# Softmax division ahead of the transposes, operand moves ahead of the pair barrier, and a later place for some products, in a two-layer streaming encoder

## The chip, the cores and the metric

One core of one Trainium2 chip runs the whole program. The metric is the device time of one execution in microseconds (us), lower is better.

## The reference

Two trunk layers over 1024 prompt frames and 64 sample frames, all in fp32. Layer 0 has two head groups: A (softmax over the own chunk and eight past chunks, with a learned position bias) and B (stick-breaking attention over the whole past). Layer 1 has C (multi-head latent attention with compressed keys, softmax over the whole past) and D (grouped queries over a short window, with a sink per head). After each mixer stands a feed-forward block with a short convolution. The part that the change rearranges is the softmax with its product:

```
def softmax_attend(q, k, v, bias, mask, scale, sink=None):
    s = jnp.einsum('...qgrd,...kgd->...grqk', q, k, preferred_element_type=jnp.float32) * scale + bias
    s = jnp.where(mask, s, NEG_INF)
    ...
        p = jax.nn.softmax(s, axis=-1)
    return jnp.einsum('...grqk,...kgd->...qgrd', p.astype(v.dtype), v)
```

B has no division: its weights are `exp(log_beta + later)`, a running sum of logarithms.

## The kernel before, in words

The stages run one after the other: norm and first projections, four pairs of heads of A, four of B, the rest of the output projection, feed-forward 0, the input projections of layer 1, four pairs of C, four of D, output projection, feed-forward 1, final norm. The code is written engine by engine: each engine (TensorE = PE, VectorE = DVE, ScalarE = ACT, GpSimd = POOL, and SP for loads) has its own list of instructions, executed in order, and semaphores tie them together. There is no planner; the order is the order of the calls in the loops over `step`.

A pair is worked on in 18 units: nine query tiles (eight of 128 frames and one of 64), two heads each. For a unit PE makes the scores (`pe_scores`, L638), DVE takes bias and maximum (`ve_front`: L887 and L891 in A, L895 and L897 in C, L887 and L893 in D), ACT takes the exponential and its row sum (`sc_weights`, L785 in A and D, L781 in C), PE transposes the weights into PSUM (`pe_turn`, L660), ACT or DVE copies them back to SBUF (`read_turned`, L796), and PE multiplies them with the values (`pe_out`, L681). A step of a loop takes the next unit's scores, a share of the next pair's projections (`project` or `products`, L295 in A and B, L287 in C) and the transposes of the present unit. In D and in the last pair of B the projections are those of the output (L1324), whose results DVE adds to `x` (L1358). The projection has one PSUM bank, `pot`; a result leaves it on ACT (L332) or DVE (L333, and L339 to L342 for the rotated part) before the next one starts. In A and C the products with the values of a tile stand one tile behind its scores.

The division of A, C and D is done behind the product. DVE inverts the row sums and spreads them on a diagonal (`ve_diagonal`, L931 and L936), PE multiplies that with ones (L673), so that every lane of PSUM holds its query's factor, ACT copies the factors to SBUF (L762), and DVE multiplies the output with them (`ve_keep`, L946). The next tile's L673 waits until that has been kept.

B (class `Sticks`) has 26 items of at most 512 keys instead of units; DVE's running sum is L1210 and its subtraction L1215, ACT has L1151, L1158, L1160 and L1167, the scores are L1068, the transposes L1087, the values L1100.

Each pair starts with a barrier (`open`, L518 and L519): every engine drains and waits for the three others. Behind it the new pair's operands are moved from the places where the projection left them to those that scores read: `move_scalar` (L364, in C L361 and L362), `move_vector` (L375, in C L371 and L372). PE waits for both. POOL splits the weights of A and B's projections (L315, after ACT's L309), and stores keys and values.

Of the kernel before, what the change touches and what calls it, by code (L numbers as in the profile page):

```python
# [17 lines left out]
P = 128  # L18
# [208 lines left out]
class Stream:  # L227
# [129 lines left out]
    def move_scalar(self, e, p):  # L357
        m = self.m
        self.wait_left(e, p, len(self.results))
# [6 lines left out]
    def move_vector(self, e, p):  # L366
        m = self.m
        self.wait_left(e, p, len(self.results))
# [34 lines left out]
class Attend:  # L403
# [7 lines left out]
    def __init__(self, nc, mem, kind, otile, io, stream=None, first=0):  # L411
# [18 lines left out]
        self.inv, self.diagonal, self.spread = sem("inverse"), sem("inverse_diagonal"), sem("inverse_spread")  # L430
# [142 lines left out]
    def units(self, e, j, more):  # L573

        for step in range(-1, UNITS):
# [88 lines left out]
    def pe_out(self, e, j, t, more):  # L664
# [22 lines left out]
    def scalar(self, e, j, more):  # L687
        m, kind, st = self.m, self.kind, self.stream
        self.open(e, j)
        if st:  # L690
            st.move_scalar(e, j + self.p0)
        else:
            e.activation(m.q[:, :], m.o[:, bass.ds(j + self.otile, 1), :], ACT.Copy).then_inc(self.qcopied, 1)
        if more:
            st.wait_moved(e, j + self.p0)
        for step in range(-1, UNITS + 2):
            self.leave_next(e, "s", j, step, more)
            splits = Stream.BY_TILE if kind == "A" else Stream.SPLITS
            if more and not st.latent and step in splits:
                st.split_high(e, j + self.p0, splits[step])  # L700
            if kind == "B":
# [6 lines left out]
            else:  # L708
                self.sc_weights(e, j, step + 1)
# [43 lines left out]
    def sc_output(self, e, j, t):  # L753
# [4 lines left out]
        if self.kind == "B":  # L758
            m.apart(e)
            e.activation(m.o[:, bass.ds(j + self.otile, 1), q0:q0 + nq], m.po[:, 0:nq], ACT.Copy).then_inc(self.kept, 1)  # L760
        else:
            e.activation(m.spread[:, 0:nq], m.po[:, P:P + nq], ACT.Copy).then_inc(self.spread, 1)  # L762
# [68 lines left out]
    def vector(self, e, j, more):  # L831
        m, kind, st = self.m, self.kind, self.stream
        self.open(e, j)
        if st:
            if kind != "C":
                e.wait_ge(m.cache_in, (j + self.p0) * 32 + 32)
            st.move_vector(e, j + self.p0)
# [10 lines left out]
        for step in range(-1, UNITS + 2):  # L848
            self.leave_next(e, "v", j, step, more)
            if not more and self.tail and step <= UNITS:  # L850
                self.tail.leave(e, j if kind == "D" else 0, step)
# [5 lines left out]
            elif kind == "C":  # L857
                self.ve_front(e, j, step + 1)
            else:
                if step == -1:  # L860
                    self.ve_front(e, j, 0)
                self.ve_front(e, j, step + 2)
            if step == -1:
                self.read_v(e, "v", j)
            if kind != "B":
                if step % 2 and 0 < step < UNITS:
                    self.ve_diagonal(e, j, step // 2)
                if step >= 3 and step % 2:
                    self.ve_keep(e, j, (step - 3) // 2)
# [51 lines left out]
    def ve_diagonal(self, e, j, t):  # L921

        m, kind = self.m, self.kind
        nq, s8 = self.nq(2 * t), (2 * t) % 8
        total = m.rowsum[0:nq, s8:s8 + 2]
        per = 2 if kind == "D" else 1
        e.wait_ge(self.probs, j * UNITS + 2 * t + 2)
        if kind == "D":
            e.tensor_tensor(total, total, m.esink[0:nq, s8:s8 + 2], ALU.add).then_inc(self.inv, 1)
            e.wait_ge(self.inv, j * per * NQT + per * t + 1)  # L930
        e.reciprocal(total, total).then_inc(self.inv, 1)  # L931
        e.wait_ge(self.inv, j * per * NQT + per * t + per)
        if t:
# [1299 lines left out]
```

## Time and profile before

| | |
|---|---|
| median of 3 runs | 3321.75 us (3313.51 to 3333.32) |
| profiled execution | 3322.09 us, its span 3320.5 us |
| busy in the span | PE 3052.3 (92%), DVE 1766.5 (53%), ACT 953.4 (29%), POOL 630.9 (19%) |
| mean granted TensorE clock | 0.969 |

Busy time of PE is the union of its matmuls' modelled durations, which overlap; how long a group holds PE is read from one start to the next. "Idle before" of a row is time in which its engine had nothing to do, with the instruction that released it.

### The profile page before, as it was taken

How to read it: one execution, taken by the hardware profiler on the slowest of the kernel's cores; microseconds unless marked ns; L12 is line 12 of the kernel's file. 1: busy time of each engine (PE TensorE's matmuls, PEld its weight loads, DVE VectorE, ACT ScalarE, POOL GpSimd, SP SyncE). 2: the span in 40 equal slices, each digit the busy share in tenths (PEclk: the TensorE clock that was granted, in tenths of full speed). 3: DMA queues.
4: the chain of work that ended last, by engine and by line, in shares of the span. 5: the costliest groups of instructions: out<-in, count | busy, mean ns of one | idle time of the engine just before them, and what ended most of it. 6: DMA issues, size and time to landing. Idle time of an engine off the chain costs nothing. (4 is left out here: it accounts for less than half of the span.)

```text
span 3320.5 us, 49778 instructions
## 1 busy us (share of the span) xinstructions
PE 3052.3 (92%) x17728; PEld 2597.0 (78%) x17728; DVE 1766.5 (53%) x3274; ACT 953.4 (29%) x2161; POOL 630.9 (19%) x352
## 2 busy tenths in 40 slices
PE   5888888889899999999999979988989999999997
PEld 4777777765699999999966545555569999999996
DVE  4333367774575555556541444545547655556555
ACT  3333367763321111111110124345432111111111
POOL 2111111100232332322300000000023222323320
PEclk8999999999999999999999999989999999999998
DMA  2111111000111111111011100000011111111111
GB/s 91 36 40 39 39 48 36 29 27 26 39 58 46 46 41 44 46 45 46 26 44 38 33 17 8 6 4 20 28 42 52 45 46 39 45 45 44 43 35 54
DMA packets 52790, 127.50 MB, mean 38 GB/s; under 512 B 11760, under 2 KB 19968, under 8 KB 52640
## 3 DMA queue, kind: packets, MB, share of 16 engines
q1 hardware_dynamic: 44160, 108.33, 10.2%
q0 software_dynamic: 5312, 16.80, 1.5%
q8 instruction: 118, 1.93, 0.2%
q10 hardware_dynamic: 3168, 0.18, 0.1%
q14 instruction: 32, 0.26, 0.0%
HBM read 111.52 MB, written 13.76 MB: 38 GB/s over the span
## 5 line engine op out<-in xcount | busy, mean ns | idle before, releaser
L1450 PE MATMUL ps<-hh,wh 128*128 128x384 f32 (+1 forms) x2112 | 697.5, 330 | 30.8 <-POOL wl L1571 17.7
L1450 PE MATMUL ps<-hl,wh 128*128 128x384 f32 (+1 forms) x2112 | 696.1, 330 | 0.0
L1450 PE MATMUL ps<-hh,wl 128*128 128x384 f32 (+1 forms) x2112 | 695.5, 329 | 0.0
L1571 POOL TENSOR_TENSOR wl<-raw,wh 128x1024 fp32r<-128x1024 f32 x132 | 382.4, 2897 | 1014.0 <-ACT wh L1505 1014.0
L1450 PEld LDWEIGHTS ps<-hh,wh 128*128 128x128 f32 x2112 | 400.0, 189 | 35.9 <-POOL wl L1571 18.8
L1450 PEld LDWEIGHTS ps<-hh,wl 128*128 128x128 f32 x2112 | 400.2, 190 | 0.0
L1450 PEld LDWEIGHTS ps<-hl,wh 128*128 128x128 f32 x2112 | 398.7, 189 | 0.4
L1505 ACT ACTIVATE wh<-raw 128x1024 fp32r<-128x1024 f32 x132 | 138.6, 1050 | 428.3 <-PE pot L1471 295.8
L295 PE MATMUL pot<-hh_mix,wh_mix 128*128 128x384 f32 (+1 forms) x576 | 210.3, 365 | 41.8 <-ACT q_next L332 15.9
L1515 ACT ACTIVATE tail<-u 128x2 f32<-128x2 f32 x88 | 17.9, 203 | 713.3 <-DVE u L1625 713.3
L1643 DVE SCALAR_TENSOR_TENSOR gates<-u,par,gates 128x1090 f32<-128x1090 f32 x88 | 203.9, 2317 | 3.1
L295 PE MATMUL pot<-hl_mix,wh_mix 128*128 128x384 f32 (+1 forms) x576 | 194.1, 337 | 0.0
L295 PE MATMUL pot<-hh_mix,wl_mix 128*128 128x384 f32 (+1 forms) x576 | 193.6, 336 | 0.0
L1471 PE MATMUL pst<-gh,wh 128*128 128x322 f32 (+1 forms) x528 | 175.5, 332 | 14.5 <-DVE x L1658 14.5
L1658 DVE TENSOR_TENSOR x<-pst,x 128x384 f32<-128x384 f32 (+1 forms) x264 | 139.6, 535 | 92.6 <-PE pst L1471 90.8
L1277 PE MATMUL ps<-hn,w 128*128 128x384 f32 (+1 forms) x576 | 178.5, 471 | 4.6 <-DVE hn L136 4.6
L1471 PE MATMUL pst<-gl,wh 128*128 128x322 f32 (+1 forms) x528 | 173.7, 329 | 0.0
L1471 PE MATMUL pst<-gh,wl 128*128 128x322 f32 (+1 forms) x528 | 173.3, 328 | 0.0
L1624 DVE TENSOR_TENSOR u<-ps,rms_ffn 128x256 f32<-128x256 f32 x88 | 37.4, 425 | 244.8 <-PE ps L1450 244.7
L1277 PEld LDWEIGHTS ps<-hn,w 128*128 128x128 f32 x576 | 109.3, 190 | 73.2 <-issue 4.1
L295 PEld LDWEIGHTS pot<-hh_mix,wh_mix 128*128 128x128 f32 x576 | 112.9, 196 | 66.0 <-issue 30.7
L1622 DVE TENSOR_TENSOR u<-ps,rms_ffn 128x384 f32<-128x384 f32 x176 | 96.9, 552 | 122.2 <-PE ps L1450 122.1
(270 smaller groups left out, 5781.8 us busy)
## 6 DMA issues: line engine op xcount, KB each, us to landing
raw<-in_ffn_w SPq DMA_DIRECT2D x132, 512.0 KB, 3.2
w<-in_w SPq DMA_DIRECT2D x64, 256.0 KB, 2.6
w<-in_w SPq DMA_DIRECT2D x12, 512.0 KB, 3.6
w<-in_w_out SPq DMA_DIRECT2D x16, 256.0 KB, 2.7
strip<-in_bias POOLq DMA_DIRECT2D x5, 640.0 KB, 4.1
x<-in_x SPq DMA_DIRECT2D x4, 768.0 KB, 9.1
out_y<-x SPq DMA_DIRECT2D x2, 1536.0 KB, 6.3
out_bv<-vt POOLq DMA_DIRECT2D x4, 512.0 KB, 3.0
```

What stands on the lines that cost most here:

```text
L295: mm = e.matmul(m.pnext[:, 0:b - a], y[:, half % 3, at], x[:, k, a:b], start=start, stop=last and y is m.wl)
L1277: mm = e.matmul(m.ps[pb][:, off:off + b - a], m.w[:, unit % self.ring, k * P:(k + 1) * P], self.moving(k, a, b), start=k == 0, stop=k == K ...
L1450: mm = e.matmul(bank[:, 0:b - a], w[:, n % 3, k * P:(k + 1) * P], x[:, k, a:b], start=k == 0 and first, stop=k == KT - 1 and w is m.wl)
L1471: mm = e.matmul(bank[:, 0:b - a], w[:, n % 3, col:col + P], x[:, 2 * par + k, a:b], start=k == 0 and first, stop=k == 1 and w is m.wl)
L1505: e.activation(m.wh[:, s, :], m.raw[:, s, :], ACT.Copy).then_inc(self.high, 1)
L1515: e.activation(m.tail[:, g % 2, 2 * tile, :], row[:, SEQ:SEQ + 2], ACT.Copy)
L1571: e.tensor_tensor(m.wl[:, n % 3, :], m.raw[:, n % 3, :], m.wh[:, n % 3, :].bitcast(F32), ALU.subtract).then_inc(self.low, 1)
L1622: e.tensor_tensor(row[:, 2 + a:2 + b], bank[:, 0:b - a], rms[:, 0:b - a], ALU.mult).then_inc(self.left, 1)
L1624: e.tensor_tensor(row[:, 2 + a:2 + SEQ], bank[:, 0:SEQ - a], rms[:, 0:SEQ - a], ALU.mult)
L1643: e.scalar_tensor_tensor(out[:, :], row[:, 2:T + 2], w(2), out[:, :], ALU.mult, ALU.add).then_inc(self.conv, 1)
L1658: e.tensor_tensor(m.x[:, mt, a:b], bank[:, 0:b - a], m.x[:, mt, a:b], ALU.add).then_inc(self.banks_free, 1)
```

## The change

Four things, all in the order and the kind of work of A, B, C and D; the feed-forward blocks, the projections and the loads stay.

1. Division: `ve_scale` multiplies the weights of a unit in place, in SBUF, by the inverse of their row sum, ahead of the transposes. `pe_turn` waits for that (`scaled`) instead of for the exponential. The diagonal, its product with ones, the copy of the factors and the multiplication of the output go; ACT copies the output from PSUM as it already does in B.
2. Order within a step: on DVE `ve_scale` and `ve_front` stand ahead of the departure of the projection's result, on ACT the exponential does.
3. Moves: the operands of the next pair are moved in step 18 of A and C and steps 26 and 27 of B, before the barrier, once the last scores of the pair are made.
4. Places: in C the second share of the projection stands ahead of the values and the transposes of the step. In B the values come one step later on PE, and the copies out of PSUM one step later on ACT and DVE.

```diff
     def move_vector(self, e, p):
         m = self.m
-        self.wait_left(e, p, len(self.results))
+        self.wait_left(e, p, 9 if self.latent else 6)
+        if not self.latent:
+            e.wait_ge(m.cache_in, p * 32 + 32)
...
             if step >= 0 or more:
                 self.project(e, j, step, more, 0)
+                self.project(e, j, step, more, 1)
             if step >= 2 and step % 2 == 0:
                 self.pe_out(e, j, step // 2 - 1, more)
             if step >= 0:
                 self.pe_turn(e, j, step)
-            if step >= 0 or more:
-                self.project(e, j, step, more, 1)
...
     def pe_turn(self, e, j, u):
         m, nq = self.m, self.nq(u)
-        e.wait_ge(self.probs, j * UNITS + u + 1)
+        e.wait_ge(self.scaled, j * UNITS + u + 1)
...
-        if self.kind != "B":
-            e.wait_ge(self.diagonal, j * NQT + t + 1)
-            m.apart(e)
-            for h in range(2):
-                e.matmul(m.po[HEAD * h:HEAD * h + HEAD, P:P + nq], m.ones[0:nq, 0:HEAD], m.diag[0:nq, h, 0:nq],
-                         start=True, stop=True, skip_group_check=True)
...
     def scalar(self, e, j, more):
...
-        if st:
-            st.move_scalar(e, j + self.p0)
-        else:
+        if not st:
             e.activation(m.q[:, :], m.o[:, bass.ds(j + self.otile, 1), :], ACT.Copy).then_inc(self.qcopied, 1)
...
         for step in range(-1, UNITS + 2):
+            if kind != "B":
+                self.sc_weights(e, j, step + 1)
             self.leave_next(e, "s", j, step, more)
...
+            if more and step == UNITS:
+                e.wait_ge(self.scores, j * UNITS + UNITS)
+                st.move_scalar(e, j + self.p0 + 1)
...
     def vector(self, e, j, more):
...
-            self.leave_next(e, "v", j, step, more)
-            if not more and self.tail and step <= UNITS:
-                self.tail.leave(e, j if kind == "D" else 0, step)
...
             elif kind == "C":
+                self.ve_scale(e, j, step)
                 self.ve_front(e, j, step + 1)
             else:
+                self.ve_scale(e, j, step)
                 if step == -1:
                     self.ve_front(e, j, 0)
                 self.ve_front(e, j, step + 2)
+            self.leave_next(e, "v", j, step, more)
+            if more and step == UNITS:
+                e.wait_ge(self.scores, j * UNITS + UNITS)
+                if kind == "A":
+                    e.wait_ge(self.kv_out, j * 64 + 64)
+                st.move_vector(e, j + self.p0 + 1)
+            if not more and self.tail and step <= UNITS:
+                self.tail.leave(e, j if kind == "D" else 0, step)
...
-                if step % 2 and 0 < step < UNITS:
-                    self.ve_diagonal(e, j, step // 2)
-                if step >= 3 and step % 2:
-                    self.ve_keep(e, j, (step - 3) // 2)
...
+    def ve_scale(self, e, j, u):
+
+        if not 0 <= u < UNITS:
+            return
         m, kind = self.m, self.kind
+        nq, w, s8 = self.nq(u), self.keys(u)[1] - self.keys(u)[0], u % 8
+        total = m.rowsum[0:nq, s8:s8 + 1]
+        wk = self.wk(u)[0:nq, 0:w]
         per = 2 if kind == "D" else 1
+        e.wait_ge(self.probs, j * UNITS + u + 1)
         if kind == "D":
+            e.tensor_tensor(total, total, m.esink[0:nq, s8:s8 + 1], ALU.add).then_inc(self.inv, 1)
+            e.wait_ge(self.inv, j * per * UNITS + per * u + 1)
         e.reciprocal(total, total).then_inc(self.inv, 1)
+        e.wait_ge(self.inv, j * per * UNITS + per * u + per)
+        e.tensor_scalar(wk, wk, total, None, ALU.mult).then_inc(self.scaled, 1)
...
-            if s - 3 in self.ends:
-                self.pe_out(e, j, self.ends[s - 3], more)
+            if s - 4 in self.ends:
+                self.pe_out(e, j, self.ends[s - 4], more)
...
         if 0 <= i < self.per and self.use_by[4 + i] == who:
+            if self.items[i][0]:
+                e.wait_ge(self.out, j * NQT + self.items[i][0])
             self.read_turned(e, who, j, 4 + i, more)
...
+            if more and s == self.per:
+                e.wait_ge(self.scores, j * self.per + self.per)
+                st.move_scalar(e, j + self.p0 + 1)
...
-            self.read_item(e, "s", j, s - 2, more)
-            if s - 4 in self.ends:
-                self.sc_output(e, j, self.ends[s - 4])
+            self.read_item(e, "s", j, s - 3, more)
+            if s - 5 in self.ends:
+                self.sc_output(e, j, self.ends[s - 5])
...
+            if more and s == self.per + 1:
+                e.wait_ge(self.scores, j * self.per + self.per)
+                e.wait_ge(self.kv_out, j * 64 + 64)
+                st.move_vector(e, j + self.p0 + 1)
```

Three places in the engines' lists. The first is PE in a pair of A, from the transposes of tile 4's second head to the values of that tile (L660, L638, L673, L681 before; L661, L639, L676 now). Before:

```order
L660 MATMUL pst<-ident,wk 128x128 [waits A_turned_read_by_vector,A_probs,A_turned_read_by_scalar]
L660 MATMUL pst<-ident,wk 128x128 x3
L623 REGISTER_ALU
L638 MATMUL ps<-k,q 128x512 [waits A_front]
L638 MATMUL ps<-k,q 128x512
L638 MATMUL ps<-k,q 128x128 x2
L670 REGISTER_ALU [waits A_output_kept]
L673 MATMUL po<-over,ones 64x128 [waits A_inverse_diagonal]
L673 MATMUL po<-over,ones 64x128
```

Now:

```order
L661 MATMUL pst<-ident,wk 128x128 [waits A_turned_read_by_vector,A_scaled,A_turned_read_by_scalar]
L661 MATMUL pst<-ident,wk 128x128 x3
L624 REGISTER_ALU
L639 MATMUL ps<-k,q 128x512 [waits A_front]
L639 MATMUL ps<-k,q 128x512
L639 MATMUL ps<-k,q 128x128 x2
L669 REGISTER_ALU
L512 REGISTER_ALU [waits A_output_kept]
```

The two products with ones and their wait are gone, and the transposes wait for the scaled weights. The second place is DVE in the same pair, around the departure of a key projection's result (L333). Before:

```order
L333 COPY k_next<-pot 128x384 [waits projected0]
L880 REGISTER_ALU
L514 REGISTER_ALU [waits A_scores]
L887 ISA wk,mx<-ps,strip 128x640 [waits A_turned]
L887 ISA mx 128x1
L891 TENSOR_SCALAR negmax<-mx 128x1 [waits A_vector_part]
L931 RECIPROCAL rowsum<-rowsum 128x2 [waits A_probs]
L932 REGISTER_ALU
L936 TENSOR_SCALAR over<-ident,rowsum 128x128 [waits A_out,A_inverse]
L936 TENSOR_SCALAR over<-ident,rowsum 128x128
L946 ISA [waits A_out,A_inverse_spread]
L946 TENSOR_TENSOR o<-po,over 128x128
```

Now:

```order
L927 RECIPROCAL rowsum<-rowsum 128x1 [waits A_probs]
L929 TENSOR_SCALAR wk<-wk,rowsum 128x512 [waits A_inverse]
L873 REGISTER_ALU
L516 REGISTER_ALU [waits A_scores]
L880 ISA wk,mx<-ps,strip 128x640 [waits A_turned]
L880 ISA mx 128x1
L884 TENSOR_SCALAR negmax<-mx 128x1 [waits A_vector_part]
L328 REGISTER_ALU
L333 COPY k_next<-pot 128x384 [waits projected0]
```

The departure has moved behind the bias and maximum (L880 now), a scaling stands ahead of both, and the three instructions on diagonal and output are gone. The third place is DVE at the end of a pair of C, where the loop branches back. Before:

```order
L333 COPY hn<-pot 128x448 [waits projected1]
L946 ISA [waits C_out,C_inverse_spread]
L946 TENSOR_TENSOR o<-po,rms 128x64
L531 REGISTER_ALU
L531 COMPARE_AND_BRANCH
L371 COPY hn<-kn_next 64x1344 [waits pairs1_left_by_vector,pairs1_left_by_scalar,C_opened]
L372 COPY hn<-hn 32x1090
L371 COPY hn<-kn_next 64x1344
L372 COPY hn<-hn 32x1090
```

Now:

```order
L333 COPY hn<-pot 128x448 [waits projected1]
L261 ISA [waits C_scores]
L261 REGISTER_ALU [waits pairs1_left_by_scalar]
L373 COPY hn<-kn_next 64x1344 [waits pairs1_left_by_vector]
L374 COPY hn<-hn 32x1090
L373 COPY hn<-kn_next 64x1344
L374 COPY hn<-hn 32x1090
L533 REGISTER_ALU
L533 COMPARE_AND_BRANCH
```

The four copies of the move now come before the branch, and so before the barrier, and the multiplication of the last output is no longer DVE's.

## Rows read from the trace of the kernel before

**Rows 1.** Windows of pairs: us; PE, PEld, DVE, ACT, POOL busy; PEclk; DMA share, GB/s

```profile
186.00:266.70 80.70, 70.14 (x513) 59.21 (x513) 29.34 (x108) 30.57 (x80) 11.48 (x13) 0.96 0.13 41
266.70:349.80 83.10, 72.72 (x513) 61.43 (x513) 29.33 (x108) 30.57 (x80) 11.48 (x13) 0.92 0.12 39
...
518.20:605.40 87.20, 77.03 (x549) 62.31 (x549) 62.22 (x108) 63.18 (x143) 11.37 (x12) 0.98 0.11 34
...
2017.50:2094.60 77.10, 70.20 (x425) 42.81 (x425) 37.22 (x100) 29.75 (x75) 0.00 (x0) 0.93 0.03 9
```

**Rows 2.** PE's waits in the second pair of A: us, times, longest

```profile
PE ps L638 <- DVE negmax L891: 3.3, 3, 1.1
PE po L673 <- DVE o L946: 3.1, 3, 1.7
```

**Rows 3.** Groups of PE: the products of the diagonals

```profile
L673 PE MATMUL po<-rms,ones 128*64 128x128 f32 (+1 forms) x288 | 33.8, 292 | 1.5 <-DVE o L946 1.4
...
L673 PE MATMUL po<-over,ones 128*64 128x128 f32 (+1 forms) x144 | 15.9, 297 | 12.4 <-DVE o L946 12.4
```

**Rows 4.** Timeline of PE in the second pair of A: start, us, engine, line

```profile
206.91 0.44 PE L673 MATMUL po<-over,ones 128*64 128x128 f32 x4
207.18 0.27 PE L681 MATMUL po<-pt,vtok 128*64 128x128 f32 x1
```

**Rows 5.** Timeline of DVE and POOL, the same pair

```profile
219.37 0.56 DVE L333 COPY k_next<-pot 128x384 f32<-128x384 f32 x1 [4.62 <-PE pot L295]
...
220.96 1.58 DVE L936 TENSOR_SCALAR over<-ident,rowsum 128x128 f32<-128x128 f32 x2
...
221.00 1.27 POOL L315 TENSOR_TENSOR wl_mix<-w,wh_mix 128x512 fp32r<-128x512 f32 x1 [5.70 <-ACT wh_mix L309]
```

**Rows 6.** Timeline of POOL and ACT between the first two pairs of A

```profile
184.46 1.25 POOL L315 TENSOR_TENSOR wl_mix<-w,wh_mix 128x512 fp32r<-128x512 f32 x1 [6.37 <-ACT wh_mix L309]
...
186.54 1.11 ACT L364 ACTIVATE q<-q_next 128x1090 f32<-128x1090 f32 x1 [1.54 <-POOLq L518]
```

**Rows 7.** PE's waits in the second pair of B

```profile
PE pot L295 <- DVE k_next L333: 2.6, 2, 1.3
PE ps L1068 <- ACT q L364: 2.1, 1, 2.1
PE ps L1068 <- DVE wk L1215: 1.5, 3, 0.7
```

**Rows 8.** Timeline of DVE and PE between the first two pairs of C

```profile
2014.83 0.62 DVE L333 COPY hn<-pot 128x448 f32<-128x448 f32 x1 [1.72 <-PE pot L287]
...
2017.07 0.85 DVE L371 COPY hn<-kn_next 64x1344 f32<-64x1344 f32 x1 [0.65 <-POOLq L518]
...
2020.40 0.76 PE L638 MATMUL ps<-hn 96*128 96x128 f32 x2 [4.71 <-DVE hn L372]
```

**Rows 9.** Timeline in the last pair of C, units of 896 and 1024 keys

```profile
2212.52 0.98 PE L660 MATMUL pst<-ident,wk 128*128 128x128 f32 x7
...
2218.41 1.23 DVE L895 TENSOR_REDUCE mx<-ps 128x1 f32<-128x1024 f32 x1 [0.22 <-PE ps L648]
...
2219.86 1.11 ACT L781 ACTIVATE wk<-ps,negmax 128x1024 f32<-128x1024 f32 x1 [1.20 <-DVE negmax L897]
...
2220.48 1.09 PE L660 MATMUL pst<-ident,wk 128*128 128x128 f32 x8
```

**Rows 10.** Groups of DVE: nearest kinds to the scaling and its reciprocal

```profile
L1639 DVE TENSOR_SCALAR gates<-u,par 128x1090 f32<-128x1090 f32 x88 | 76.4, 868 | 4.2
...
L936 DVE TENSOR_SCALAR rms<-ident,rowsum 128x128 f32<-128x128 f32 x144 | 34.1, 279 | 7.6 <-PE po L681 2.2
...
L931 DVE RECIPROCAL rowsum<-rowsum 128x2 f32<-128x2 f32 (+1 forms) x108 | 17.0, 158 | 4.2 <-ACT wk L781 3.0
```

**Rows 11.** PE's waits in the second pair of D and in the second of C

```profile
PE pot L1324 <- DVE x L1358: 1.9, 3, 0.6
...
PE pot L287 <- DVE hn L342: 1.4, 2, 0.7
```

More of the change, by code:

```diff
@@ L429, in __init__ @@
         self.out, self.kept = sem("out"), sem("output_kept")
-        self.inv, self.diagonal, self.spread = sem("inverse"), sem("inverse_diagonal"), sem("inverse_spread")
+        self.inv, self.scaled = sem("inverse"), sem("scaled")
         self.qcopied = sem("q_copied")
@@ L757, in sc_output @@
         e.wait_ge(self.out, j * NQT + t + 1)
[L758 to L762, printed above, removed]
+        m.apart(e)
+        e.activation(m.o[:, bass.ds(j + self.otile, 1), q0:q0 + nq], m.po[:, 0:nq], ACT.Copy).then_inc(self.kept, 1)
     def sc_weights(self, e, j, u):
@@ L919, in ve_sticks @@
         e.tensor_tensor(wk, self.m.ps[u % 2][0:nq, 0:w], wk, ALU.subtract).then_inc(self.mid, 1)
-    def ve_diagonal(self, e, j, t):
+    def ve_scale(self, e, j, u):
+        if not 0 <= u < UNITS:
+            return
         m, kind = self.m, self.kind
-        nq, s8 = self.nq(2 * t), (2 * t) % 8
-        total = m.rowsum[0:nq, s8:s8 + 2]
+        nq, w, s8 = self.nq(u), self.keys(u)[1] - self.keys(u)[0], u % 8
+        total = m.rowsum[0:nq, s8:s8 + 1]
+        wk = self.wk(u)[0:nq, 0:w]
         per = 2 if kind == "D" else 1
-        e.wait_ge(self.probs, j * UNITS + 2 * t + 2)
+        e.wait_ge(self.probs, j * UNITS + u + 1)
         if kind == "D":
-            e.tensor_tensor(total, total, m.esink[0:nq, s8:s8 + 2], ALU.add).then_inc(self.inv, 1)
-            e.wait_ge(self.inv, j * per * NQT + per * t + 1)
+            e.tensor_tensor(total, total, m.esink[0:nq, s8:s8 + 1], ALU.add).then_inc(self.inv, 1)
+            e.wait_ge(self.inv, j * per * UNITS + per * u + 1)
         e.reciprocal(total, total).then_inc(self.inv, 1)
-        e.wait_ge(self.inv, j * per * NQT + per * t + per)
-        if t:
-            e.wait_ge(self.out, j * NQT + t)
-        for h in range(2):
-            ins = e.tensor_scalar(m.diag[0:nq, h, 0:nq], m.ident[0:nq, 0:nq], total[:, h:h + 1], None, ALU.mult)
-        ins.then_inc(self.diagonal, 1)
-    def ve_keep(self, e, j, t):
-        m = self.m
-        nq, q0 = self.nq(2 * t), self.qcol(2 * t)
-        e.wait_ge(self.out, j * NQT + t + 1)
-        e.wait_ge(self.spread, j * NQT + t + 1)
-        m.apart(e)
-        e.tensor_tensor(m.o[:, bass.ds(j + self.otile, 1), q0:q0 + nq].rearrange("p a c -> p (a c)"), m.po[:, 0:nq],
-                        m.spread[:, 0:nq], ALU.mult).then_inc(self.kept, 1)
+        e.wait_ge(self.inv, j * per * UNITS + per * u + per)
+        e.tensor_scalar(wk, wk, total, None, ALU.mult).then_inc(self.scaled, 1)
     def gpsimd(self, e, j, more):
@@ L1041, in tensor @@
         st.wait_moved(e, j + self.p0)
-        for s in range(-2, self.per + 3):
+        for s in range(-2, self.per + 4):
             if s % 2 == 0 and s + 2 < self.per:
@@ L1122, in scalar @@
         self.open(e, j)
-        st.move_scalar(e, j + self.p0)
         if more:
             st.wait_moved(e, j + self.p0)
-        for s in range(-2, self.per + 5):
+        for s in range(-2, self.per + 6):
             if more:
@@ L1171, in vector @@
         self.open(e, j)
-        e.wait_ge(m.cache_in, (j + self.p0) * 32 + 32)
-        st.move_vector(e, j + self.p0)
         if more:
             st.wait_moved(e, j + self.p0)
-        for s in range(-2, self.per + 5):
+        for s in range(-2, self.per + 6):
             if more:
@@ L1185, in vector @@
                 self.read_v(e, "v", j)
-            self.read_item(e, "v", j, s - 2, more)
+            self.read_item(e, "v", j, s - 3, more)
     def ve_cap(self, e, j, i):
@@ L1891, in _ @@
                     st.first(e, "s")
+                    st.move_scalar(e, 0)
                     a.pairs(e, a.scalar)
```

10 lines of the change are left out of this document (4 added, 6 removed).

## The prediction

> **What bounds the kernel now.** I read the views in this order: the page's shares, the windows of single pairs, the waits and groups of TensorE (PE), then the timelines at the places that the change touches. PE is busy for 92% of the span and VectorE (DVE) for 53%, so time goes only where PE issues less, waits less or runs at a higher clock. The feed-forward blocks are not touched; the change acts on the 16 pairs. The windows show what can be had there [rows 1]: the second pair of A takes 80.70 us with 70.14 of PE, the second of C 77.10 with 70.20. Some ten and seven us of a pair are PE's waits. In A most of them sit on the scores' wait for DVE's maximum and on the diagonals' wait for the kept output [rows 2]. The clock column matters as well: the third pair of A does the same work as the second, at 0.92 of the granted clock against 0.96, with 72.72 us of PE against 70.14 [rows 1].
>
> The sum is made against the profiled execution, 3322.09 us with a span of 3320.5. It lies 0.3 us above the median of the three runs, so no correction is needed. Those runs lie 0.3% around their median; about 0.5%, 17 us, is what a measurement of this kernel can tell from no change.
>
> **The division, PE's part.** The products with ones are 288 rows in C and D and 144 in A [rows 3], four to a query tile: 108 tiles. Their modelled durations overlap; how long they hold PE is the step from the first of them at 206.91 to the first value product at 207.18, 0.27 us [rows 4]. That is 9.7 us in each of A, C and D. In A the last tile of a pair counts for nothing, since another engine holds the barrier there (below), which leaves 8.6.
>
> **The division, DVE's and ACT's part.** A unit now needs a reciprocal, 0.16 us, and a scaling in place. No row shows that scaling at its widths. The nearest are the diagonal, 0.279 us at 128 columns, and a tensor_scalar of 1090 columns, 0.868 [rows 10]; I take the line between them, 0.59 at 640 and 0.80 at 1024. It runs beside PE's projections and costs nothing as long as these last. In A the tight unit is the second head of a tile: DVE reaches its scaling only after it has read the first head's transposes, and PE has half a tile's projection to do meanwhile. I read about 0.7 us of slack there and let 0.3 us a pair come back. DVE loses two diagonals and a multiplication per tile in return, so its load hardly moves, and ACT's copy of the output replaces its copy of the factors.
>
> **The order on DVE in A.** At 219.37 DVE takes a key result out of the projection's bank after having waited 4.62 us for it, and the next bias and maximum is queued behind it [rows 5]. PE then waits for that maximum: 3.3 us in a pair, three times [rows 2]. With the departure behind it the maximum can start as soon as its transposes are done, so 3.0 us of a pair go. The wait for the kept output, 3.1 us [rows 2], goes too: it stood behind the same maximum, the reciprocals and the diagonals, while ACT's copy of the output stands behind an exponential only, a whole tile ahead of its use. Per pair 6.1, less the 0.3 from above, less 0.3 for a wait on transposed weights that a diagonal's 0.27 covered: 5.5, for four pairs 22.
>
> **The moves.** ACT's move of the queries takes 1.11 us behind the barrier of A [rows 6], DVE's four copies in C hold PE for 4.71 [rows 8]. Ahead of the barrier they run beside PE's last transposes and values. In A, POOL's last subtraction ends at 185.71 and ACT is released by POOL only at 186.54 [rows 6]; the barrier stays there and the 1.1 us of the move are all that goes, at four boundaries (three inside A, one to B): 4.4. In B I take the same 1.1 of the 2.1 [rows 7] at three: 3.3. ACT's move stands ahead of the last exponential there, which is queued behind it for 1.1 us; the values of the tile before cover that on PE. DVE's move stands ahead of the last copy out of PSUM, whose transposes come later still. In C the copies now start at the departure of the last result, 2014.83 plus 0.62 [rows 8]. The first of four begins at 2017.07 and PE at 2020.40, so they last 3.3; with the 0.6 that the barrier took before the first copy PE can start near 2019.4 instead of 2020.40, and the transposes that moved behind the projection save 0.3 more: 1.3 at three boundaries, 3.9.
>
> **C and D, the rest.** In C the wait for departures (1.4 us of the rotated part [rows 11]) should go, since values and transposes now lie between two projections: 4.0 over three pairs. Against that stands a longer chain, since DVE's next maximum queues behind the scaling, which waits for ACT. At 1024 keys maximum, exponential, reciprocal and scaling are 1.23 + 1.11 + 0.16 + 0.80 [rows 9, 10], with handoffs about 4 us a unit. In the last pair of C, without projections, PE needs 7.96 us for two such units (2212.52 to 2220.48 [rows 9]). That is level, so I give 3 us back there and 1 in the others. C: 9.7 + 4.0 - 4.0 = 9.7. In D the departure of the output projection now queues behind a scaling and a maximum; PE already waits for it 1.9 us a pair [rows 11]. I bound what is added between 0 and 2.5 us a pair, take 1.2, and get 9.7 - 4.8 = 4.9.
>
> **B.** Its copies out of PSUM stood in the step of the transposes they read, so DVE and ACT ran in step with PE. One step later the departures (2.6 us a pair) and the subtraction (1.5) need not hold PE [rows 7]. The added wait on the previous tile's values holds only an engine that has a step in hand. I take 4.0 for three pairs and 5.0 for the last: 17. The bounds are 0 (the running sums bind) and 28 (every wait goes).
>
> **The clock.** The granted share is a mean over stretches at 2.4 GHz and at 1.2. Lost full-speed time is the rest of the share by the window's length: 3.2 and 6.6 us in the two pairs of A, 1.7 in that of B, 5.4 in that of C [rows 1]. Between the two pairs of A, 3.4 us more of it made 2.6 us more of PE, 0.75 for one. For all pairs of A, B and C the loss is 2 x (3.2 + 6.6) + 4 x 1.7 + 4 x 5.4 = 48. What PE did before a fall was to wait, so I expect shorter waits to save 0.4 of it: 48 x 0.4 x 0.75 = 14. The bounds are 0 and 36.
>
> **Sum.** 8.6 + 22 + 4.4 + 3.3 + 3.9 + 9.7 + 4.9 + 17 + 14 = 87.8. 3322.1 - 87.8 gives **3234 us**.
>
> **A rule against it.** One diagonal pair of DVE lasted 1.58 us at 220.96 instead of about 0.48, while POOL's subtraction ran from 221.00 for 1.27 [rows 5]. As a mechanism: a scaling that meets a subtraction is late by some 1.1 us. A pair of A has six subtractions; if each met a scaling without slack, 4 x 6 x 1.1 = 26 us would come back and the time would be 3260. The Trainium skill ("SBUF — State Buffer", section "Who interferes with whom") says that a VectorE op in a two-port mode and a GpSimd op take a shared port pair in turns, the loser waiting for the whole instruction. By that rule, and the trace agrees with it here, the new scalings are exposed to it. I give it little, because the subtractions follow ACT's splits at even steps, where DVE should be past its scaling.
>
> **The rivals.** *Only the direct part counts.* The running sums bind B, departures bind D, the clock falls behind every barrier as before: 87.8 - 17 - 4.9 - 14 leaves 52, so 3270. For it: in B's pair of 87.2 us DVE and ACT are busy 62 and 63 [rows 1], with handoffs between them. *The scaling becomes PE's wait (slower).* If transposes in A, C and D wait for the whole division, the price is 18 reciprocals (2.8 us) and 18 scalings a pair (8.7 in A, 9.6 in C, 6.2 in D), with D's addition of the sinks priced like the reciprocal: four pairs each make 143 us. Against 88 saved the time is 3377. It decides from 62% of the division exposed, that is when the projections between two transposes are shorter than the chain. It would show first in D and in the last pair of C. Against it: PE has half a tile of projections or a unit's scores between two transposes. *Level.* About that share exposed, 3310 to 3338. *The clock stays up.* Most dips vanish, 3205.
>
> **How the numbers follow.** Chances: my sum 0.60 (3210 to 3258), only the direct part 0.17, the port 0.08, clock 0.04, level 0.05, slower 0.06. The first four are faster by over 0.5% (below 3305): 0.89. The range leaves out the ends: 3200 to 3285.
>
> **What would show it.** No products with ones. A quarter of each part comes off the windows of rows 1: A's second pair near 72 us, B's near 82, C's near 73. In A the waits for maximum and kept output are gone and a barrier's gap is under 2 us; in C it is near 3.4. Wrong would be: transposes that wait for the scaling, D's waits on departures grown by more than 2.4 us a pair, B pairs still at 87.

## The result, and the profile after

The changed kernel takes 3383.28 us (median of four runs) against 3317.63 before: 1.019 times the time, 95% interval 1.016 to 1.022. It is slower by 1.9%, where 3234 us had been forecast. One of the four runs took 6093.17 us, for a reason that nothing on record shows, and the ratio leaves it out. The profiled execution took 3384.64 us, 62.6 more than that of before.

The stretches from PE's first scores of one class to its first scores of the next show at once that most of the loss has one place:

| stretch | before, us | changed, us | difference | forecast |
|---|---|---|---|---|
| A, four pairs | 327.5 | 285.9 | -41.6 | -41 |
| B to C's first scores | 1512.2 | 1497.4 | -14.8 | -22 |
| C, four pairs | 286.8 | 388.1 | **+101.2** | -20 |
| D and all behind it | 1089.2 | 1108.1 | +18.9 | -5 |

(The forecast of a row is its terms of the sum, with the 14 us of the clock shared out by the lost time that each stage had.) The first scores of A and of B, before and then after the change:

```profile
104.77 0.58 PE L638 MATMUL ps<-k,q 64*128 64x128 f32 x2 [4.11 <-ACT q L364]
432.23 0.58 PE L1068 MATMUL ps<-k,q 64*128 64x128 f32 x2 [3.08 <-ACT q L364]
```

```profile
103.59 0.46 PE L639 MATMUL ps<-k,q 64*128 64x128 f32 x3 [3.95 <-ACTq L520]
389.46 0.49 PE L1050 MATMUL ps<-k,q 64*128 64x128 f32 x4 [2.62 <-ACTq L520]
```

Single pairs are given from one barrier of DVE to the next. Where a pair of one class follows another of the same class, that comes to the same. Between A and B it does not: DVE now reaches the barrier 8.5 us ahead of PE's first scores of B instead of 2.1, and by DVE's barriers A would seem to gain 48 us and B 8. The windows of single pairs after the change, in the order of A's second pair, B's second and third, C's second and last, and D's second; the columns are the stretch, its length, each engine's busy time with its instructions, and the granted clock:

```profile
core 0: us, PE busy (x) PEld busy (x) DVE busy (x) ACT busy (x) POOL busy (x), PEclk, DMA share, GB/s
166.67:237.76 71.09, 66.97 (x478) 57.17 (x479) 31.27 (x109) 30.16 (x80) 11.76 (x14) 0.95 0.15 46
...
472.00:555.20 83.20, 75.51 (x550) 60.98 (x550) 63.36 (x108) 63.26 (x142) 11.72 (x12) 1.00 0.11 35
555.10:639.03 83.93, 76.83 (x549) 62.06 (x549) 63.11 (x107) 63.12 (x142) 11.73 (x12) 0.98 0.10 32
...
1994.23:2106.89 112.66, 83.69 (x389) 49.13 (x389) 41.51 (x100) 30.30 (x75) 0.00 (x0) 0.83 0.02 6
...
2216.39:2270.00 53.61, 45.06 (x324) 29.01 (x324) 33.95 (x87) 25.57 (x66) 0.00 (x0) 0.97 0.02 6
...
2315.50:2359.22 43.72, 33.57 (x186) 18.89 (x187) 24.49 (x115) 21.46 (x84) 1.26 (x2) 0.96 0.07 18
```

A's second pair has fallen from 80.7 us to 71.1 (the third, 83.1 before, took 71.3), B's from 87 to 83 or 84 [rows 1]. The last pair of C, which streams no projection of a next pair, has fallen too, to 53.6. The three pairs of C that do stream have risen from 77 [rows 1] to 112 us (the first to 112.5, the third to 109.5), and in the second PE is *busier* there: 83.69 us for 70.20, with fewer matmuls (389 for 425), at a granted clock of 0.83 instead of 0.93. So two things came together: waits, and matmuls at the lower clock. PE's waits in the second pair of C (us in total, times, the longest):

```profile
PE pot L287 <- DVE hn L342: 8.2, 3, 2.8
PE pot L287 <- ACT kn_next L332: 6.0, 2, 3.3
PE pot L287 <- ACT qn_next L332: 3.4, 2, 2.0
PE ps L639 <- POOLq L520: 2.6, 1, 2.6
PE pot L287 <- ACT hn L332: 2.3, 1, 2.3
PE pot L287 <- DVE hn L333: 2.1, 1, 2.1
PE pot L287 <- DVE kn_next L333: 1.9, 1, 1.9
PE pot L287 <- DVE qn_next L333: 1.4, 1, 1.4
...
PE pst L661 <- DVE wk L929: 0.2, 1, 0.2
```

Seven of these groups are waits of the projection for its one bank, `pot`, to be emptied: eleven handovers, 25.3 us in a pair. Before, four handovers made 1.9 us, 1.4 of them the rotated part's [rows 11]. The transposes' wait for the scaling, on which the forecast's slower rival rested, is 0.2 us. One handover in the order of time, first on DVE, then on PE:

```profile
2040.58 0.16 DVE L927 RECIPROCAL rowsum<-rowsum 128x1 f32<-128x1 f32 x1 [0.95 <-ACT wk L775]
2040.78 0.55 DVE L929 TENSOR_SCALAR wk<-wk,rowsum 128x640 f32<-128x640 f32 x1
2041.24 0.82 DVE L888 TENSOR_REDUCE mx<-ps 128x1 f32<-128x640 f32 x1
2042.10 0.15 DVE L890 TENSOR_SCALAR negmax<-mx 128x1 f32<-128x1 f32 x1
2042.19 0.49 DVE L339 TENSOR_TENSOR ropes<-pot,rot 64x322 f32<-64x322 f32 x1
...
2043.23 0.49 DVE L342 TENSOR_TENSOR hn<-ropes 64x322 f32<-64x322 f32 x1
```

```profile
2038.79 0.43 PE L287 MATMUL pot<-cq,w 128*128 128x322 f32 x1
2039.06 0.60 PE L661 MATMUL pst<-ident,wk 128*128 128x128 f32 x4
2039.50 1.25 PE L639 MATMUL ps<-hn 96*128 96x512 f32 x4
2040.67 0.33 PE L649 MATMUL ps<-causal,ones 128*64 128x64 f32 x2
2043.77 1.86 PE L287 MATMUL pot<-ckv,w 128*128 128x448 f32 x2 [2.76 <-DVE hn L342]
```

The product was complete at 2039.2. Its departure (L339 to L342) began only at 2042.19, because the reciprocal, the scaling and the maximum of the *next* scores stand ahead of it on DVE, and those scores (2039.50, 2040.67) stand ahead of the next product on PE. PE could do nothing but wait for a chain that it had itself started. The Trainium skill ("PSUM — Partial Sum Buffer", section "Engine vs sequencer instructions") says that the queues of ScalarE, VectorE and GpSimdE are strict FIFO; this trace agrees: a departure 3 us overdue did not pass the work in front of it.

In D the same shows on a smaller scale. Of the second pair of D:

```profile
PE pot L1312 <- DVE x L1346: 6.2, 5, 1.5
```

That was 1.9 us before [rows 11]. In A the waits for maximum and kept output [rows 2] are gone:

```profile
PE ps L639 <- POOLq L520: 2.3, 1, 2.3
PE po L676 <- ACT o L790: 1.4, 2, 0.8
...
```

### The profile page after: what moved, and what is told of

It is laid out like the page before. It is cut to its first block and busy times, and to the rows that moved or that the text cites. A ratio compares the mean times of both kernels' runs of the same rounds, so it can differ in the third digit from the quotient of the medians.

```text
span 3383.1 us, 48802 instructions
## 1 busy us (share of the span) xinstructions
PE 3056.5 (90%) x17296; PEld 2586.4 (76%) x17296; DVE 1802.4 (53%) x3310; ACT 952.8 (28%) x2161; POOL 633.1 (19%) x352
## 5 line engine op out<-in xcount | busy, mean ns | idle before, releaser
L1438 PE MATMUL ps<-hh,wh 128*128 128x384 f32 (+1 forms) x2112 | 697.4, 330 | 29.6 <-POOL wl L1559 17.7
L1503 ACT ACTIVATE tail<-u 128x2 f32<-128x2 f32 x88 | 17.9, 203 | 713.3 <-DVE u L1613 713.3
L1459 PE MATMUL pst<-gh,wh 128*128 128x322 f32 (+1 forms) x528 | 175.6, 333 | 14.5 <-DVE x L1646 14.5
L1265 PEld LDWEIGHTS ps<-hn,w 128*128 128x128 f32 x576 | 109.2, 190 | 73.3 <-issue 4.3
```

Source lines behind the costliest of these rows:

```text
L1265: mm = e.matmul(m.ps[pb][:, off:off + b - a], m.w[:, unit % self.ring, k * P:(k + 1) * P], self.moving(k, a, b), start=k == 0, stop=k == K ...
L1438: mm = e.matmul(bank[:, 0:b - a], w[:, n % 3, k * P:(k + 1) * P], x[:, k, a:b], start=k == 0 and first, stop=k == KT - 1 and w is m.wl)
L1459: mm = e.matmul(bank[:, 0:b - a], w[:, n % 3, col:col + P], x[:, 2 * par + k, a:b], start=k == 0 and first, stop=k == 1 and w is m.wl)
L1503: e.activation(m.tail[:, g % 2, 2 * tile, :], row[:, SEQ:SEQ + 2], ACT.Copy)
```

## The experiments

The theory after the result (*order*): a departure that stands in a later step than the end of its product must not stand behind work on that step's scores. In A the step of both is the same (`leave_next` has a line of its own for A). In C, `share` lets result n end on PE one step before `leave_next` hands it out on ACT and DVE. The rivals: *scaling* (the chain maximum, exponential, scaling has become too long for a unit) and *places* (with both shares of the projection ahead of values and transposes the departure has no cover). Pair times are from barrier to barrier of DVE in each run's profile; a time "in one run" has no interval of its own.

**c_first.** Departures at the front of the step again, in C alone.

```diff
+            if kind == "C":
+                self.leave_next(e, "s", j, step, more)
             if kind != "B":
                 self.sc_weights(e, j, step + 1)
-            self.leave_next(e, "s", j, step, more)
+            if kind != "C":
+                self.leave_next(e, "s", j, step, more)
...
             elif kind == "C":
+                self.leave_next(e, "v", j, step, more)
                 self.ve_scale(e, j, step)
                 self.ve_front(e, j, step + 1)
...
-            self.leave_next(e, "v", j, step, more)
+            if kind != "C":
+                self.leave_next(e, "v", j, step, more)
```

> The changed kernel, with the departures of C's projection put back to the front of a step on DVE and ACT; all else stays. Theory (order): in C a product ends a step before its departure stands, and the departure now queues behind the maximum or the exponential of scores that PE issues just before it wants the bank; so the three streaming pairs of C fall from 112 us to about 75 (73 to 79), their clock rises from 0.85 to above 0.92, and the kernel takes some 3384 - 3 x 36 = 3276 us. Rival (scaling): the chain maximum, exponential, scaling is too long for a step, so the pairs stay above 105 us. Rival (places): both shares of the projection ahead of values and transposes leave the departure without cover, so they stay above 100.

3278.88 us, 0.988 of before (0.986 to 0.991). C's streaming pairs: 75.1, 72.8, 73.4 us, at a granted clock of 0.95 to 0.98. One part of edit 2, undone for one class, turns a loss of 1.9% into a gain of 1.2%. Scaling and places stayed in.

**c_early.** The new order stays, but C's departures stand in the step in which PE ends the product.

```diff
     def leave_next(self, e, who, j, step, more):
+        if self.kind == "C":
+            step += 1
...
```

(The reads of the turned values move ahead of the first departure, which would otherwise wait for itself.)

> The changed kernel, its order kept (scaling and maximum ahead of the departure), but in C the departure stands one step earlier, in the step in which PE ends the product. Theory (order): what hurts is only that the departure stands behind work on scores of a later step; C's streaming pairs take 71 to 76 us, the kernel 3255 to 3280. If the queue behind scaling and maximum as such is the cause (rival), the pairs stay above 90 us.

3271.21 us, 0.986 of before (0.984 to 0.989); pairs 74.9, 72.0, 71.7. PE's waits in the second, and its window:

```profile
PE ps L639 <- POOLq L520: 2.6, 1, 2.6
PE po L676 <- ACT o L792: 0.6, 1, 0.6
PE pot L287 <- DVE hn L342: 0.4, 1, 0.4
PE pst L661 <- DVE wk L931: 0.2, 1, 0.2
```

```profile
1956.71:2028.72 72.01, 67.82 (x389) 39.67 (x389) 41.85 (x100) 29.75 (x75) 0.00 (x0) 0.98 0.03 9
```

This balances the account of a pair. The departure waits fell from 25.3 to 0.4 us and PE's busy time from 83.69 to 67.82: 24.9 + 15.9 = 40.8, and the pair fell by 40.7. PE's 389 matmuls are the same, so the 15.9 us go with the lower clock (0.83 against 0.98). That they are the clock's alone is not shown: in before_c_order (below) PE is busy 6.0 us longer than before (76.19 for 70.20), where by the granted clocks (0.90 of 99.1 us, 0.93 of 77.1) only some 4.5 us of full-speed time were lost.

**c_noscale.** No scaling in C.

```diff
             elif kind == "C":
-                self.ve_scale(e, j, step)
                 self.ve_front(e, j, step + 1)
...
-        e.wait_ge(self.scaled, j * UNITS + u + 1)
+        e.wait_ge(self.probs if self.kind == "C" else self.scaled, j * UNITS + u + 1)
```

> The changed kernel without the reciprocal and the scaling of the weights in C (C's output is not divided), order and places as changed. Theory (order): DVE's and ACT's departures still wait for the next scores, so C's pairs stay at 104 to 113 us and the kernel at 3360 to 3385. Rival (scaling): the pairs fall below 85 us, the kernel to about 3290.

3383.99 us in one run; pairs 108.8, 112.4, 109.2. The rival *scaling* falls: with 18 reciprocals and scalings a pair gone, nothing is regained.

**c_part_back.** The second share of the projection behind the transposes again, order as changed.

```diff
                 self.project(e, j, step, more, 0)
-                self.project(e, j, step, more, 1)
             if step >= 2 and step % 2 == 0:
                 self.pe_out(e, j, step // 2 - 1, more)
             if step >= 0:
                 self.pe_turn(e, j, step)
+            if step >= 0 or more:
+                self.project(e, j, step, more, 1)
```

> The changed kernel with the second share of C's and the units' projection behind the transposes again, as before. Theory (order): the departure still queues behind work on the next scores, so C's streaming pairs stay at 108 to 116 us, the kernel at 3375 to 3395. Rival (places): they fall below 90 us, the kernel to about 3310.

3356.3 us in one run; pairs 101.1, 102.4, 102.1, between what the theory and what the rival had expected, as is the time. The new places are not the cause, but they make the wrong order some 10 us a pair dearer. The last results of a pair then no longer wait (18.1 us of departure waits for 25.3); why just those was not isolated.

**before_c_order.** The kernel before, with only C's departures put behind maximum and exponential.

```diff
+            if kind == "C":
+                self.sc_weights(e, j, step + 1)
             self.leave_next(e, "s", j, step, more)
...
-                self.sc_weights(e, j, step + 1)
+                if kind != "C":
+                    self.sc_weights(e, j, step + 1)
...
-            self.leave_next(e, "v", j, step, more)
+            if kind != "C":
+                self.leave_next(e, "v", j, step, more)
...
             elif kind == "C":
                 self.ve_front(e, j, step + 1)
+                self.leave_next(e, "v", j, step, more)
```

> The kernel before, with nothing but C's departures put behind the maximum (DVE) and the exponential (ACT). Theory (order): this alone costs what the change lost; C's streaming pairs rise from 77 us to 100 to 112, the kernel to 3390 to 3425. Rival (it takes the order together with the new places or the scaling): pairs below 85 us, the kernel below 3345.

3386.91 us in one run: one reordering in one class, with no scaling and no new place, costs as much as the whole change lost in the end. Pairs 98.3, 99.1, 98.7; they and the time lie just under their bands. PE's waits in the second:

```profile
PE pot L287 <- DVE hn L342: 6.1, 3, 2.7
PE pot L287 <- ACT kn_next L332: 6.0, 2, 3.3
PE ps L638 <- DVE hn L372: 4.7, 1, 4.7
PE pot L287 <- ACT qn_next L332: 3.4, 2, 2.0
PE pot L287 <- DVE qn_next L333: 1.3, 1, 1.3
PE pot L287 <- DVE kn_next L333: 1.1, 1, 1.1
```

The waits for departures are 17.9 us instead of 1.9, and the pair is 21.9 us longer than before: 1.4 us for each us waited.

**c_first_dve and c_first_act.** Only one engine's departures at the front again (one half of c_first's diff each).

> The changed kernel with only DVE's departures of C back at the front of a step; ACT's stay behind the exponential. Theory: TensorE's waits for DVE's departures, 13.6 us of a pair's 25.3, go, and those for ACT's, 11.7, stay; C's streaming pairs take 88 to 98 us, the kernel 3315 to 3345. Rival (one engine carries all of it): pairs under 80 or above 105 us.

> The changed kernel with only ACT's departures of C back at the front of a step; DVE's stay behind the maximum. Theory: the waits for ACT's departures, 11.7 us of 25.3, go; C's streaming pairs take 90 to 100 us, the kernel 3320 to 3350. Rival (one engine carries all of it): pairs under 80 or above 105 us.

c_first_dve: 3320.94 us in one run, pairs 91.5, 89.3, 88.5. c_first_act: 3332.61, pairs 94.2, 92.1, 91.9. Both engines carry it. Against the 72.0 of c_early, ACT's 11.7 us of waits cost 17.3 us and DVE's 13.6 cost 20.1: 1.5 us for each us waited. Both together cost 40.7 for 24.9, 1.6.

**cd_early.** c_early, and also the departures of the output projection (last pair of C, and D) one step earlier.

```diff
-            if not more and self.tail and step <= UNITS:
-                self.tail.leave(e, j if kind == "D" else 0, step)
+            if not more and self.tail and step < UNITS:
+                self.tail.leave(e, j if kind == "D" else 0, step + 1)
```

> The changed kernel with departures one step earlier in C, and also those of the output projection in the last pair of C and in D. Theory (order): C's streaming pairs stay at 71 to 75 us; D's pairs, 46 and 44 us with the changed order, fall below 42 and the last pair of C to 54 or less, since the bank is taken over ahead of the next scaling and maximum; the kernel takes 3271 - 4 x 3 - 2 = 3257 us (3248 to 3264). Rival: D is held by the longer chain with the scaling, not by its departures; D's pairs stay above 43 us, the kernel at 3268 to 3274.

**3257.76 us, 0.981 of before (0.980 to 0.982)**: faster than both kernels. D's pairs take 41.7, 40.4 and 39.0 us (before 41.9, 41.7, 40.3). In the second, as before the change, PE waits for departures 1.9 us in three places:

```profile
PE pot L1314 <- DVE x L1348: 1.9, 3, 0.6
```

The last pair of C took 57.1 us, not 54 or less: its part of the expectation was wrong, since PE waits for no departure there with the new order either. The saving stands in D.

The last four runs undo one edit each in this version, to size the other terms.

**a_order_back.** A's departures at the front of the step again.

```diff
+            if kind == "A" and step > -1:
+                self.leave_next(e, "s", j, step, more)
             if kind != "B":
                 self.sc_weights(e, j, step + 1)
...
+                if kind == "A":
+                    self.leave_next(e, "v", j, step, more)
                 self.ve_scale(e, j, step)
...
```

> The version with the departures healed in C and D (3258 us), with only A's departures back at the front of a step on DVE and ACT. Theory: in A the product ends in the step in which its departure stands, so there the new order is right; undone, TensorE waits for the maximum again (3.3 us a pair) and for the scaling that now stands behind the departure; A's pairs rise from 71.5 to 78 to 88 us, the kernel to 3285 to 3325. Rival (A's gain comes from the division alone): A's pairs stay below 74 us, the kernel below 3270.

3292.98 us, 0.992 of before (0.990 to 0.994). A's pairs take 79.7, 80.8, 82.1, 78.1 us for 72.0, 71.4, 71.9, 71.4: 34 us over four. Of the 40 us that A had gained in that version between first scores, 5 are left (322.6 us for 287.2; 327.5 before the change). The same order that ruins C carries A. PE's waits in the second pair:

```profile
PE pst L661 <- DVE wk L937: 5.5, 4, 1.5
PE po L676 <- ACT o L795: 2.8, 5, 0.8
...
PE ps L639 <- DVE negmax L892: 0.4, 2, 0.2
```

Here is the wait of the forecast's slower rival, transposes for the scaling, 5.5 us a pair. The maximum's wait that I expected back stays at 0.4.

**moves_back.** The operands' moves behind the barrier again, in A, B and C.

```diff
-        if not st:
+        if st:
+            st.move_scalar(e, j + self.p0)
+        else:
...
-            if more and step == UNITS:
-                e.wait_ge(self.scores, j * UNITS + UNITS)
-                st.move_scalar(e, j + self.p0 + 1)
...
```

> The version of 3258 us with the moves of all operands back behind the barrier. By the prediction's terms the moves are worth 4.4 + 3.3 + 3.9 = 11.6 us: 3269 (3265 to 3275). Rival (the gap also costs the clock behind it): 3278 or more. Rival (the barrier's own wait hides them): under 3262.

3268.39 us, 0.984 of before (0.982 to 0.985): 10.6 us more, where the terms said 11.6. The total fits, its parts do not. Between the first scores of the classes, the profile has A 0.3 us shorter (4.4 longer expected), B up to C 9.0 longer (3.3) and C 3.9 longer (3.9). Two executions of the same code of A differ by 1.3 us (285.9 in the changed kernel, 287.2 in cd_early), so the moves in A are worth at most about 1. In B the clock is part of it, as one rival had said: in the second pair (86.3 us for 83.2) PE waits only 0.8 us longer behind the barrier, but has a granted clock of 0.96 instead of 1.00 and is busy for 78.0 us instead of 75.6.

**b_places_back.** B's values and copies one step earlier again.

```diff
-            if s - 4 in self.ends:
-                self.pe_out(e, j, self.ends[s - 4], more)
+            if s - 3 in self.ends:
+                self.pe_out(e, j, self.ends[s - 3], more)
...
-            self.read_item(e, "v", j, s - 3, more)
+            self.read_item(e, "v", j, s - 2, more)
...
```

> The version of 3258 us with B's values and copies back where they were, one step earlier. By the prediction's term they are worth 17 us: 3275. By what B's pairs show (83 us for 87, of which 1.1 is the moves) they are worth 2 to 3 us a pair: 3265 to 3270. Rival (worth nothing, B's gain is the moves and the clock): 3256 to 3260.

3269.1 us, 0.986 of before (0.983 to 0.988). The first barrier of C stands 9.1 us later in the profile (1893.48 against 1884.41); pairs 2 and 3 take 86.1 and 87.3 us for 83.2 and 84.1. The places are worth 9 by the profiles and 11 by the medians, not 17.

**c_part_back2.** The diff of c_part_back, in this version.

> The version of 3258 us with the second share of the projection behind the transposes, as before. Theory: with the departures healed the values and transposes between two products are the departure's cover; without them C's streaming pairs rise from 73 to 75 to 79 us, the kernel to 3264 to 3277. Rival (the scores of the next unit are cover enough): pairs within 1 us of 73, the kernel 3255 to 3261.

3259.89 us, 0.982 of before (0.981 to 0.984), not to be told from cd_early by its time, as the rival had expected. C's streaming pairs take 75.6, 74.5, 74.4 us for 74.8, 72.0, 73.4. With healthy departures the new places are worth 1 to 2.5 us a pair in the profiles, less than I expected of them.

## Why the prediction was wrong

**The step that failed** is "C and D, the rest". It said that in C "the wait for departures (1.4 us of the rotated part [rows 11]) should go, since values and transposes now lie between two projections". They do lie there, but no departure could use that cover: DVE and ACT come to it one step later, behind the next scores' maximum and exponential. I had priced edit 2 in A, where product and departure share a step, and in D; in C I let only the next maximum queue behind the scaling, and did not ask in which step C's product ends. Instead of 4.0 us saved over three pairs, each of the three waits some 23 us more for its departures, and PE is busy 12 to 13 us longer at the lower clock: +101 us in C where -20 was forecast. The row that should have warned me was in [rows 11]: a departure that PE waits for at all, under the old order, has no slack to lend. Runs c_first and c_early show the step, before_c_order shows it without the rest of the change.

**D**, in the same part, had the mechanism, but size and bounds were wrong. I took 1.2 us a pair of added departure waits between 0 and 2.5; it was 4.3 (1.9 to 6.2). The sign named as a refutation, "grown by more than 2.4 us a pair", is what came.

**The clock** was forecast to give back 14 us, from shorter waits. In C it took some 16 us a pair, since the waits grew. The price of it came out near: c_early lost 1.4 us of full-speed time in its pair (0.02 of 72) and the changed kernel 19.2 (0.17 of 112.66), and 17.7 more of it made 15.9 more of PE, 0.9 for one where I had read 0.75.

**What was right.** A: 41 us forecast, 42 measured, and the waits for maximum and kept output are gone. It is not right term by term: a_order_back shows that the order saves a wait on the scaling rather than the maximum's, moves_back that the moves in A, priced at 4.4, are worth about nothing. The barrier of A holds 2.3 us, over the 2 that I named. All moves together: 11.6 forecast, 10.6 measured, in part by luck, since 9 of them fall in B, where 3.3 were priced. The barrier of C takes 2.6 us instead of 4.7 [rows 8], better than the 3.4 forecast. The direct parts of C: with the departures healed, its four pairs take 277.1 us for 286.8, 9.7 less (12.6 in c_early's profile), where 13.6 was forecast without the clock.

**B** was over-priced: 9 to 11 us for the places by b_places_back, not 17. I had expected the departures' wait (2.6 us a pair for the keys' results [rows 7], 3.8 for all) to go. It did not; in B's third pair after the change four of DVE's departures still hold PE:

```profile
PE pot L295 <- DVE k_next L333: 2.0, 2, 1.1
PE pot L295 <- DVE vt L333: 1.4, 1, 1.4
...
PE pot L295 <- DVE q_next L333: 0.8, 1, 0.8
```

In B too the departure stands in the step after its product's last share. What did shrink is the wait for the subtraction (1.5 to 0.6 us) and the gap at the barrier (2.1 to 1.2), and 1.4 us of idle time ahead of the values, for which the profile names no release, are gone. Subtraction and idle time come back in b_places_back.

**The rivals.** The slower one gave 3377 us, close to the result, for a reason that the run refutes: transposes that wait for the scaling (0.2 us in each streaming pair of C, 2.3 in the last, where 1 and 3 were allowed for). A number that comes near is no evidence for its mechanism. Of the port rival the mechanism came and the price did not: in each pair of A two of the 18 scalings met a subtraction of POOL. One of 256 columns took 1.13 us instead of 0.35, one of 512 columns 0.71 instead of 0.49. In the second pair:

```profile
187.00 1.28 POOL L315 TENSOR_TENSOR wl_mix<-w,wh_mix 128x512 fp32r<-128x512 f32 x1 [5.50 <-ACT wh_mix L309]
187.31 1.13 DVE L929 TENSOR_SCALAR wk<-wk,rowsum 128x256 f32<-128x256 f32 x1
```

The profile shows no wait of PE for a scaling in A, so these cost it nothing that can be seen there. That the subtractions come where DVE should be past its scaling, my reason for giving the rival little, was wrong for two of the six in a pair. The 32 scalings of 640 columns met none and took 552 to 555 ns, against my estimate of 0.59 us; at 1024 columns, for which I wrote 0.80 (the line that I drew gives 0.83), it was 0.75.

**The sum again.** cd_early is what the forecast described, with the wrong step healed: 3257.8 us against 3234. Between the first scores of the classes A is 40.3 us shorter than before (41 forecast), B up to C 14.5 (22), C 9.7 (20, with 6 for its share of the clock), and D with all behind it 0.3 longer (5 shorter). So of the 24 us between the two times some 8 are B's, 10 C's, and 5 a loss in feed-forward 1 that I had not foreseen (below). Without that loss D's row would be about the 5 us forecast.

## What to carry to other kernels

Before an operation moves within a step, write down for each class in which step its input ends and in which step it stands. If the step is a later one, it is already overdue, and whatever is put ahead of it must not wait for something that the starved engine issues first. The cure that kept both gains was not to choose an order but to move the departure into the step of its producer. A wait of TensorE that recurs every ten us or so can cost more than itself: here 1.4 to 1.6 us for each us waited.

## What the runs showed of the hardware that was not expected

*Short waits, half clock.* Eleven waits of 1.4 to 3.3 us in a pair of 112 us took the granted mean to 0.83 (0.98 in c_early, without them). The two levels show in the projection's matmuls of 448 columns. Two in a row took 1.86 us at 2043.77, behind a wait of 2.76 us, at a granted 0.50, which is 1.2 GHz; the next two took 1.02 us at 1.00, which is 2.4 GHz:

```profile
2050.76 1.02 PE L287 MATMUL pot<-ckv,w 128*128 128x448 f32 x2
```

The Trainium skill ("TensorE: Matmul & The Clock Gate", section "A second HAM failure mode: psum-queue depth-cycling") tells of another kernel in which frequent small idle times between groups of matmuls make the clock swing between its two levels. This trace agrees in what it shows: the granted clock changes between 0.50 and 1.00 throughout the pair, and the price is the one above.

*A loss in code that was not touched.* Feed-forward 1 took 6 us more than before, from its first matmul to its last 775.2 us for 769.3, with the same instructions. PE's waits in it, before and then after the change:

```profile
PE ps L1450 <- issue: 3.6, 3, 1.9
```

```profile
PE ps L1438 <- issue: 9.8, 8, 1.6
```

"issue" is time for which the profile shows no wait. cd_early has 9.2 us of it, also eight times; feed-forward 0 took the same time before and after, within 0.4 us. It is no chance of one execution: in the profiles of the changed kernel and of the eleven runs built on it PE stops eight times there (7.5 to 10.9 us), in those of the kernel before and of before_c_order three times (3.6 and 2.7). After the change the stops come in pairs, eight matmuls apart, and the pairs 864 matmuls apart, at the same place of the loop each time. Around them the instruction queue of the DMA moves three blocks within 10 us (2721 to 2731 us), between them one (2800 to 2810). That the loading of instructions holds PE there is a guess; no run was made to find the cause, so it stays open.
